# Waits for the eight down banks of a feed-forward, put in front of each bank's first product

## The diff under test

The loop that takes the eight down banks no longer waits for them. The wait for a bank now stands in the loop over the output tiles, ahead of the bank's first product, under the condition that this is the segment's first row (`hidden_at == 0`). The number of waits, their values, the products and their order stay as they are.

```diff
--- before.py
+++ after.py
@@ -564,9 +564,7 @@
                         if jobs is None:
                             jobs = []
                             for p in "AAAAVVVV":
-                                j = pe.take(p)
-                                pe.wait_ge(freed[p][j % 4], pe.opens(j, p))
-                                jobs.append((p, j))
+                                jobs.append((p, pe.take(p)))
                             hidden_at = 0
                         pe.wait_ge(v_pe, pe.next(v_pe))
                     pe.wait_ge(used[c % WEIGHT_SLOTS], pe.splits(c))
@@ -577,6 +575,8 @@
                             rhs = [m[r, hidden_at, 0:n] for m in (hid_hi, hid_lo)]
                             last = i == len(chunks) - 1 and q == len(tiles) - 1
                             for t, (p, j) in enumerate(jobs):
+                                if hidden_at == 0:
+                                    pe.wait_ge(freed[p][j % 4], pe.opens(j, p))
                                 ins = products(banks[p][j % 4][:, 0:n], w, (r, q, slice(t * P, t * P + P)), rhs,
                                                hidden_at == 0, last, q == 0 and t == 0)
                                 if last:
```

## The program it belongs to

```python
def swiglu(h, w_gate, w_up, w_down):
    return (jax.nn.silu(h @ w_gate) * (h @ w_up)) @ w_down
...
x = x + 0.5 * mx[2] * swiglu(modulate(rms_norm(x), mx[0], mx[1]), *ffn1)
```

## Where the time went without the edit

| What | us |
| --- | --- |
| time before, median of 3 (3542.95 to 3546.3) | 3544.82 |
| time of the profiled execution | 3545.57 |
| its span | 3543.8 |
| TensorE busy with products | 3260.5 (92%) |
| VectorE busy | 1632.1 (46%) |
| ScalarE busy | 1229.9 (35%) |
| share of TensorE in the chain of waits | 82% |
| leading part of a weight chunk, ScalarE L405, mean of 264 | 1.909 |
| remaining part of a weight chunk, VectorE L411, mean of 264 | 2.292 |

### One profiled run, no edit

One profiled execution on the slowest core, in us unless ns is written; L12 is line 12 of the kernel. 1 busy time (PEld: TensorE's weight loads), 2 busy tenths in 40 slices (PEclk: granted clock), 3 DMA queues, 4 the chain that ended last, 5 costly groups with the idle time before them and its releaser, 6 DMA issues.

```text
span 3543.8 us, 50889 instructions
## 1 busy us (share of the span) xinstructions
PE 3260.5 (92%) x20636; PEld 2702.1 (76%) x20636; DVE 1632.1 (46%) x2216; ACT 1229.9 (35%) x1826; POOL 62.4 (2%) x27
## 2 busy tenths in 40 slices
PE   6999989988999999999999999999589999995898
PEld 4777757554888778886647999978479999784798
DVE  2222348763333333333464555525645555256454
ACT  4222233553222242222254444412234444122343
POOL 0000012000000000000000000001000000010000
PEclk8999989999999999999999999999699999997999
DMA  6544311562222222222204444522035454220353
GB/s 276 194 155 155 131 60 60 206 234 83 95 95 95 83 83 95 95 95 96 102 5 155 179 155 177 179 107 73 1 131 179 154 180 178 106 73 1 121 186 109
DMA packets 60691, 437.44 MB, mean 123 GB/s; under 512 B 6752, under 2 KB 8032, under 8 KB 8160
## 3 DMA queue, kind: packets, MB, share of 16 engines
q1 hardware_dynamic: 59216, 424.70, 32.8%
q0 software_dynamic: 576, 7.26, 0.5%
q10 hardware_dynamic: 720, 2.91, 0.2%
HBM read 433.78 MB, written 1.05 MB: 123 GB/s over the span
## 4 chain that ended last, share of the span: by engine, by line
PE 82%; DVE 10%; ACT 4%; DMA 2%; issue 2%; DVEq 0%; SPq 0%; ACTq 0%
PE bankA L541 28%; PE bankV L541 27%; PE bankA L474 12%; PE bankV L474 4%; PE bankA L380 2%; DMA ring<-in_stream 2%; DVE arena L813 2%; PE bankA L952 1%; PE bankV L915 1%; ACT arena L328 1%; PE bankV L1611 1%; DVE arena L433 1%; PE bankA L941 1%; ACT h_hi L335 1%; DVE arena L817 1%
## 5 line engine op out<-in xcount | busy, mean ns | idle before, releaser
L411 DVE TENSOR_TENSOR w_lo<-ring,w_hi 128x2048 fp32r<-128x2048 f32 x264 | 605.1, 2292 | 906.3 <-ACT w_hi L405 900.2
L405 ACT ACTIVATE w_hi<-ring 128x2048 fp32r<-128x2048 f32 x264 | 503.9, 1909 | 541.5 <-PE bankA L541 413.7
L541 PE MATMUL bankA<-h_hi,w_lo 128*128 128x256 f32 (+2 forms) x1408 | 472.1, 335 | 59.1 <-DVE h_lo L453 54.3
L541 PE MATMUL bankA<-h_lo,w_hi 128*128 128x256 f32 (+2 forms) x1408 | 462.5, 329 | 0.0
L541 PE MATMUL bankA<-h_hi,w_hi 128*128 128x256 f32 (+2 forms) x1408 | 462.2, 328 | 0.0
L541 PE MATMUL bankV<-h_hi,w_lo 128*128 128x256 f32 (+2 forms) x1408 | 456.0, 324 | 2.1 <-DVE w_lo L411 2.0
L541 PE MATMUL bankV<-h_lo,w_hi 128*128 128x256 f32 (+2 forms) x1408 | 454.3, 323 | 0.0
L541 PE MATMUL bankV<-h_hi,w_hi 128*128 128x256 f32 (+2 forms) x1408 | 454.2, 323 | 0.0
L474 PE MATMUL bankA<-hT,ring 128*128 128x256 f32 (+2 forms) x1296 | 335.4, 421 | 27.3 <-DVEq L2073 13.9
L541 PEld LDWEIGHTS bankA<-h_hi,w_lo 128*128 128x128 f32 (+1 forms) x1408 | 272.4, 193 | 104.8 <-issue 56.5
L474 PEld LDWEIGHTS bankA<-hT,ring 128*128 128x128 f32 (+1 forms) x1296 | 251.1, 195 | 108.9 <-issue 55.0
(11 more groups left out here) (265 smaller groups left out, 4560.8 us busy)
## 6 DMA issues: line engine op xcount, KB each, us to landing
ring<-in_stream SPq DMA_DIRECT2D x404, 1024.0 KB, 4.8
shared<-in_tab POOLq DMA_DIRECT2D x1, 2144.0 KB, 12.9
xT<-in_xT ACTq DMA_DIRECT2D x1, 2048.0 KB, 17.7
arena<-in_bias POOLq DMA_DIRECT2D x1, 2048.0 KB, 9.2
pk<-in_pack POOLq DMA_DIRECT2D x1, 1613.0 KB, 11.0
shared<-in_tab POOLq DMA_DIRECT2D x1, 1280.0 KB, 14.3
out<-hT SPq DMA_DIRECT2D x1, 1024.0 KB, 4.5
const<-in_const ACTq DMA_DIRECT2D x1, 513.0 KB, 6.3
```

Of the source, the lines that this page charges most:

```text
L405: act.eng.activation(w_hi[:, sp % 2, :], ring[:, c % WEIGHT_SLOTS, :], ACT.Copy).then_inc(hi_made, 1)
L411: v.eng.tensor_tensor(w_lo[:, sp % 2, :], ring[:, c % WEIGHT_SLOTS, :], w_hi[:, sp % 2, :].bitcast(F32), ALU.subtract).then_inc(used[c % W ...
L541: ins = pe.eng.matmul(out, l[wc], r, start=start and q == 0, stop=stop and q == 2)
```

## On the chip

Change in run time: -0.93%.

| | us |
| --- | --- |
| before, median of 4 (3538.77 to 3546.3) | 3543.89 |
| after, median of 4 (3505.05 to 3519.33) | 3509.69 |
| ratio, 95% interval | 0.9907 (0.9893 to 0.9922) |
| time of the profiled execution after | 3519.33 |
| its span | 3517.5 |

The kernel became 34.2 us faster by the medians; by the ratio of the runs it is 0.93%. The profiled execution is the slowest of the four, so its span is only 26.3 us shorter than that of before. Three parts of the page after matter here: TensorE's busy time, the two splits of a weight chunk, and the down products.

The account below looks back on a forecast made before the run. TensorE was taken to set the time where the change acts. Gaps of 7 x 1.42 + 15 x 1.09 + 2 x (1.9 + 0.28) = 30.6 us leave, 2 us is taken off: 3516 us, range 3510 to 3530.

Parts of the forecast that it names:

- The size of the gap: Between up and down products: 1.42 us lost per segment at 512 tokens (7 segments), 1.09 us at 256 (15).
- The wait of the eighth bank: In the down products: busy bank needed 21 products later, 4.8 or 2.5 us, against about 1.2 us until VectorE's read.
- The two segments beside the modulation: Wait on ScalarE's copy out of a bank, 1.9 + 0.28 us each, moves to the fourth bank, 2.0 us later.
- The 2 us given back to the split of the next weight tile: At 256 tokens: split starts behind the hidden tile's copy, ends some 0.3 us in time; 2 us taken off.
- The rival: Waits three products apart among down products break their flow: 192 times 0.2 us gives 3553 us; slower: chance 0.03.

Follow-up runs that it names:

- second comparison: The changed kernel run again with no edit, in more rounds, against the kernel before: 3515.28 us against 3544.19 us, ratio 0.9923.

## Afterwards

### Why the prediction was right, and which terms were not

The main cause: at the start of each down stage the kernel before held TensorE back until VectorE had read the last up tile out of the eighth bank, though that bank's first product was still 21 products away. With that one wait moved alone, and the seven others left in front, the feed-forward stretches of the trace became 26.3 us shorter, as much as with all eight moved. With all eight in front of their own banks, but the busy bank's tile made first, the kernel took 3542.6 us against 3544.2 before.

- The size of the gap: forecast from chains at 1.42 us per segment at 512 tokens and 1.09 at 256, that is 7 x 1.42 + 15 x 1.09 = 26.3 us for 22 segments. The trace after gives 26.3 us. Taking TensorE's idle time alone (20.9 us) would have been 5 us short. Most of that is a matter of counting: the profile gives a product 0.39 us at 512 tokens and 0.28 us at 256, while the next one starts after 0.23 and 0.12 us, so some 0.16 us of each gap are hidden under the last up product, about 3.5 us in 22 segments. The rest is real: by their start times the first twelve products behind a gap took 2.84 instead of 2.72 us, and 1.50 instead of 1.44, some 1.7 us in all. The forecast read the chain's 3.00 and 1.66 us as slow products; these hold the whole first product, and their sum with the gap is right all the same.
- The wait of the eighth bank would be over before its products came (4.8 or 2.5 us later against about 1.2): right, no idle time is left in front of any down product.
- The two segments beside the modulation, forecast at 1.9 + 0.28 = 2.18 us each: mis-sized. In the second, the time from the last up product to the first down product fell from 2.20 to 0.34 us; the 0.34 us are the four small products of the modulation, which lie in that place in both kernels. That is 1.86 us, as forecast. The first twelve down products took 2.83 instead of 3.00 us, 0.17 us and not 0.28, since behind the small products they do not run at 2.72 us even without a gap: 2.03 us together. In the first segment it was 2.24 - 0.34 + 4.59 - 2.83 = 3.66 us, since twelve products ran mostly at half clock there. In a second execution of the changed kernel such a stretch of 3.4 us stood elsewhere, so I count 4.1 us for both, and 1.6 us that come and go.
- The 2 us given back to the split of the next weight tile: this step failed, nothing was given back. The forecast had that split end 0.3 us in time and still took something off; it ended 0.43 us before its first use, and the down rows at 256 tokens run on in twelves of 1.44 us. (The 5.76 us that it called a row of products are the 48 products of one weight chunk, two rows.)
- The rival, 192 waits between products at 0.2 us each, falls; the 0.2 us had been taken from no row. With each bank's wait repeated in every row of products, 1408 such waits instead of 192, the kernel took 3515.4 us, and 3515.3 us without the repeats.

So the mechanism gives 26.3 + 4.1 = 30.4 us, about 3514 us. The two comparisons measured 34.2 us (3509.69 us, a hair below the range's end at 3510) and 28.9 us (3515.28 us), on either side of it. The first is larger than the traces account for: the profiled execution of that same comparison was only 26.3 us shorter, in part because a mixer that the change does not touch took 305.3 instead of 301.4 us, at a granted clock of 0.86 instead of 0.87, and in a later execution 301.7 us again. The spread of a single kernel, 3505 to 3519 us, goes largely with the granted clock: 0.957 in the three quicker runs of the first comparison, 0.955 in its slowest, 0.955 or 0.956 in the second comparison, beside 0.957 for the kernel before. What sets the clock was not tested. That the second comparison met the forecast of 3516 us within 1 us is partly luck: it fell 1.5 us short of the 30.4 us, and the 2 us wrongly taken off happened to make up for that.

The Trainium skill's page "Advanced Engine Details and Errata", section "Sequencer and Instruction Queues", says that the sequencer pushes an engine instruction into a queue and that the instruction waits for its semaphores there; its table of queue depths gives TensorE 64. The run with 1216 more waits, most of them carried by weight loads, agrees: its median is 0.15 us higher, far inside the spread of its runs. How deep the queue is, no run here shows.

The page "PSUM — Partial Sum Buffer" of the Trainium skill, section "PSUM bank collisions raise a hardware error", has the rule that accesses are to be guarded by bank and quadrant of partitions, in the simple version by bank, and not by address. The changed kernel keeps the simple version and waits for no more than that: from 3359.46 to 3359.88 VectorE reads one bank while TensorE, started at 3359.19, writes others.

### What to carry to other kernels

Put a wait in front of the first instruction that needs it, not in front of the group: what counts is which buffer is released last, and how much work that doesn't need it can run before it. Order the group so that the buffer released last is used last; spreading the waits with the busy bank used first gained only 4.6 us in the traces, and moving that one wait alone gained 26.3. Size such a gap by the chain, from the end of one steady flow to where the next one is steady; the idle column alone was 5 us short here.

### What was not expected of the hardware

- From VectorE's read of a bank to the first product that waited for it, TensorE took 0.14 us at 512 tokens and 0.04 us at 256 where one wait instruction and none stood behind the release, and 0.35 and 0.34 us in the kernel before, where three started behind it.
- The first products behind a short gap are a little slow at full clock as well, by their start times: 2.84 instead of 2.72 us for twelve at 512 tokens, and 1.50 instead of 1.44 us at 256. Behind the four small products of the modulation, without a gap, it is 2.81 us.
- TensorE's clock fell to half for 3.4 us inside the first feed-forward at a gap of about 2 us, at 167 us in the kernel before and at 267 us in one execution of the changed kernel, and did not fall there at all in another. It was worth 1.6 us in the kernel before. A second gap of the same length in the kernel before, at 321 us, was followed by full clock.
